# Rounding and subtracting weights in whole units of 2048 elements instead of halves, with a ring of three whole rounded units

### Which function is being tuned?

```python
h = _rmsnorm(x, norm_gain) @ w_in                       # 2048 -> u, z_a, q, k, v, z_b, g_a, g_b
y_ssm, h_re, h_im = _s5(u, ...)                         # complex associative scan over positions
o = _band_attention(q, k, v, rel_bias, attn_sinks)      # or _cached_attention for samples
g = jax.nn.gelu(y_ssm, approximate=False)
br_a = g * jax.nn.sigmoid(g @ w_glu + b_glu) * jax.nn.silu(z_a)
br_b = o * jax.nn.silu(z_b)
mixed = jax.nn.sigmoid(g_a) * (br_a @ w_out_a) + jax.nn.sigmoid(g_b) * (br_b @ w_out_b)
return x + mixed @ w_o
```

### Which lines change?

Rounding, subtraction and the counters between the three engines go by whole units: one ScalarE copy, one VectorE subtraction, one wait and one release on TensorE for each unit. The rounded tiles are three of 2048 elements in place of six of 1024, in the same memory. Stage 1 of a scan step now follows the unit's whole subtraction, directly before stage 2. The matmuls, the transfers and the raw ring of five stay.

```diff
-PART = UNIT // 2
-RAWS, HIS = 5, 6
+RAWS, HIS = 5, 3
...
-                    sy.wait_ge(w_used, 2 * (n - RAWS + 1))
+                    sy.wait_ge(w_used, n - RAWS + 1)
...
             def weights(n, h, c, width):
-                s = h * PART + c
-                return w_hi[(2 * n + h) % HIS][:, c:c + width], w_lo[n % RAWS][:, s:s + width]
+                s = h * (UNIT // 2) + c
+                return w_hi[n % HIS][:, s:s + width], w_lo[n % RAWS][:, s:s + width]
 
             def unit(n):
                 name, k4 = UNITS[n]
+                pe.wait_ge(w_split, n + 1)
                 for h in range(2):
-
-                    pe.wait_ge(w_split, 2 * n + h + 1)
...
-                        ins.then_inc(w_used, 1)
+                ins.then_inc(w_used, 1)
...
             def hi(n):
 
-                for h in range(2):
-                    if h == 0:
-                        act.wait_ge(w_loaded[n % RAWS], 16 * (n // RAWS + 1))
-                    i = 2 * n + h
-                    if i >= HIS:
-                        act.wait_ge(w_used, i - HIS + 1)
-                    A(w_hi[i % HIS][:], raw[n % RAWS][:, PART * h:PART * h + PART], ACT.Copy).then_inc(w_hi_done, 1)
+                act.wait_ge(w_loaded[n % RAWS], 16 * (n // RAWS + 1))
+                if n >= HIS:
+                    act.wait_ge(w_used, n - HIS + 1)
+                A(w_hi[n % HIS][:], raw[n % RAWS][:], ACT.Copy).then_inc(w_hi_done, 1)
...
             def lo(n):
 
-                for h in range(2):
-                    if h and n in between:
-                        between[n]()
-                    i = 2 * n + h
-                    c = slice(PART * h, PART * h + PART)
-                    dve.wait_ge(w_hi_done, i + 1)
-                    v.tensor_tensor(w_lo[n % RAWS][:, c], raw[n % RAWS][:, c], w_hi[i % HIS][:].bitcast(F32),
-                                    ALU.subtract).then_inc(w_split, 1)
+                dve.wait_ge(w_hi_done, n + 1)
+                v.tensor_tensor(w_lo[n % RAWS][:], raw[n % RAWS][:], w_hi[n % HIS][:].bitcast(F32),
+                                ALU.subtract).then_inc(w_split, 1)
...
                 put(n, lambda i=i: scan(i // STEP, i % STEP, 0))
-                between[n + 1] = lambda i=i: scan(i // STEP, i % STEP, 1)
-                put(n + 1, lambda i=i: scan(i // STEP, i % STEP, 2))
+                put(n + 1, lambda i=i: scan(i // STEP, i % STEP, 1), lambda i=i: scan(i // STEP, i % STEP, 2))
```

More of the change, by code:

```diff
@@ L136, in region @@
         top += -(-size // 8) * 8
-    for name, size in (("XA", 2 * KT * HALF), ("XB", 2 * KT * HALF), ("RAW", RAWS * UNIT), ("HI", HIS * PART),
+    for name, size in (("XA", 2 * KT * HALF), ("XB", 2 * KT * HALF), ("RAW", RAWS * UNIT), ("HI", HIS * UNIT),
                        ("PW", 2048), ("BST", 2048), ("ZB", W), ("BBAR", 1024), ("ZA", W), ("UB", 1056), ("VB", 1056),
@@ L154, in build @@
     w_lo = [at(f"w_lo{i}", place["RAW"] + UNIT * i, [P, UNIT], F32R) for i in range(RAWS)]
-    w_hi = [at(f"w_hi{i}", place["HI"] + PART * i, [P, PART], F32R) for i in range(HIS)]
+    w_hi = [at(f"w_hi{i}", place["HI"] + UNIT * i, [P, UNIT], F32R) for i in range(HIS)]
     pw = at("pw", place["PW"], [P, BP, 2, STEP, CH])
@@ L352, in _ @@
                 store_u(m)
-            pool.wait_ge(w_used, 2 * (last_unit("u7") + 1))
+            pool.wait_ge(w_used, last_unit("u7") + 1)
             nc.gpsimd.memset(bblk[:], 0.0).then_inc(blk_zeroed, 1)
@@ L664, in evac @@
                 g = GROUPS.index(name)
-                act.wait_ge(w_used, 2 * (last_unit(name) + 1))
+                act.wait_ge(w_used, last_unit(name) + 1)
                 b = bank_of(name)
@@ L892, in ts @@
                 st.inc(v.tensor_scalar(out, a, c1, c2, o1, o2) if o2 is not None else v.tensor_scalar(out, a, c1, None, o1))
-            between = {}
             def lo(n):
-                for h in range(2):
-                    if h and n in between:
-                        between[n]()
-                    i = 2 * n + h
-                    c = slice(PART * h, PART * h + PART)
-                    dve.wait_ge(w_hi_done, i + 1)
-                    v.tensor_tensor(w_lo[n % RAWS][:, c], raw[n % RAWS][:, c], w_hi[i % HIS][:].bitcast(F32),
-                                    ALU.subtract).then_inc(w_split, 1)
+                dve.wait_ge(w_hi_done, n + 1)
+                v.tensor_tensor(w_lo[n % RAWS][:], raw[n % RAWS][:], w_hi[n % HIS][:].bitcast(F32),
+                                ALU.subtract).then_inc(w_split, 1)
             def x_rest(h, i):
@@ L1074, in evac_u @@
             def evac_u(m):
-                dve.wait_ge(w_used, 2 * (last_unit("u%d" % m) + 1))
+                dve.wait_ge(w_used, last_unit("u%d" % m) + 1)
                 if m:
@@ L1252, in glu_bias @@
                 name = "gl%d" % i
-                dve.wait_ge(w_used, 2 * (last_unit(name) + 1))
+                dve.wait_ge(w_used, last_unit(name) + 1)
                 dve.wait_ge(late_loaded, 16)
@@ L1279, in mix @@
                     if name == "ob0":
-                        dve.wait_ge(w_used, 2 * (last_unit("gb3") + 1))
+                        dve.wait_ge(w_used, last_unit("gb3") + 1)
                     v.tensor_tensor(mixed_b[:, c], src, gb[:, c], ALU.mult).then_inc(g_free, 1)
```

### What does the profiler show before the change?

The page is one execution under the profiler, slowest core; times in us unless marked ns, Lnnn a source line. Parts: engine busy times, 40 slices in busy tenths (PEclk is TensorE's granted clock), DMA queues, the critical chain, the costliest instruction groups (busy, mean ns, idle before and its releaser), DMA issues.

```text
span 500.9 us, 6994 instructions; the slowest of 8 cores (494.2 to 500.9 us)
## 1 busy us (share of the span) xinstructions
PE 432.7 (86%) x2704; PEld 310.3 (62%) x2704; DVE 423.9 (85%) x714; ACT 292.1 (58%) x392; POOL 21.9 (4%) x42
## 2 busy tenths in 40 slices
PE   0559999989999999999979576887899889999884
PEld 0238788978989989876655243434465556556552
DVE  4899979984987867868899999999996989998772
ACT  3987684252551451548974569554666676756650
POOL 2000000010100000010300000000000000000000
PEclk9869999999999999999988899999999999999988
DMA  8999992687967656659964555587689999999960
GB/s 225 341 337 310 250 300 81 196 247 181 234 207 180 206 190 165 237 172 263 316 253 164 171 196 190 202 277 253 194 294 323 319 328 319 340 343 344 327 239 13
DMA packets 27152, 121.83 MB, mean 243 GB/s; under 512 B 11072, under 2 KB 11392, under 8 KB 13856
## 3 DMA queue, kind: packets, MB, share of 16 engines
q1 hardware_dynamic: 24688, 113.62, 70.3%
q0 software_dynamic: 2432, 7.78, 6.0%
HBM read 117.36 MB, written 4.01 MB: 242 GB/s over the span
## 4 chain that ended last, share of the span: by engine, by line
PE 46%; DVE 35%; DMA 12%; issue 3%; ACT 2%; SPq 1%; POOL 0%; DVEq 0%; ACTq 0%
PE ps L385 42%; DVE w_lo L904 17%; DMA raw<-in_wts 12%; DVE t L889 9%; DVE H L889 2%; PE ps L456 2%; PE ps L467 1%; ACT w_hi L645 1%; PE ps L507 1%; DVE sp_x L889 1%; DVE mixed_b L1285 1%; SPq L280 1%; DVE est L889 1%; DVE ga L1283 0%; PE ps L592 0%
## 5 line engine op out<-in xcount | busy, mean ns | idle before, releaser
L904 DVE TENSOR_TENSOR w_lo<-raw,w_hi 128x1024 fp32r<-128x1024 f32 x204 | 241.0, 1220 | 29.1 <-ACT w_hi L645 28.0
L645 ACT ACTIVATE w_hi<-raw 128x1024 fp32r<-128x1024 f32 x204 | 204.6, 1053 | 85.1 <-DMA raw<-in_wts 42.9
L385 PE MATMUL ps<-w_hi,x_hiB 128*80 128x512 f32 (+2 forms) x256 | 105.3, 411 | 49.9 <-DVE w_lo L904 49.9
L385 PE MATMUL ps<-w_hi,x_loB 128*80 128x512 f32 (+2 forms) x256 | 101.6, 397 | 0.0
L385 PE MATMUL ps<-w_lo,x_hiB 128*80 128x512 f32 (+2 forms) x256 | 101.3, 396 | 0.0
L385 PEld LDWEIGHTS ps<-w_hi,x_hiB 128*80 128x80 f32 (+1 forms) x256 | 40.5, 158 | 80.2 <-DVE w_lo L904 49.4
L385 PEld LDWEIGHTS ps<-w_lo,x_hiB 128*80 128x80 f32 (+1 forms) x256 | 40.5, 158 | 20.6 <-issue 3.5
L385 PEld LDWEIGHTS ps<-w_hi,x_loB 128*80 128x80 f32 (+1 forms) x256 | 40.7, 159 | 15.9 <-issue 2.7
L385 PE MATMUL ps<-x_hiA,w_hi 128*128 128x264 f32 x128 | 36.8, 288 | 1.4 <-DVE w_lo L904 1.4
L385 PE MATMUL ps<-x_loB,w_hi 128*128 128x264 f32 x128 | 36.6, 286 | 0.0
L385 PE MATMUL ps<-x_hiB,w_lo 128*128 128x264 f32 x128 | 36.5, 285 | 0.0
(11 more groups left out here) (338 smaller groups left out, 619.0 us busy)
## 6 DMA issues: line engine op xcount, KB each, us to landing
raw<-in_wts SPq DMA_DIRECT2D x102, 1024.0 KB, 8.1
x_rawB<-in_xB SPq DMA_DIRECT2D x4, 528.0 KB, 13.6
x_rawA<-in_xA SPq DMA_DIRECT2D x4, 528.0 KB, 25.8
u_scr<-ev POOLq DMA_DIRECT2D x8, 264.0 KB, 4.7
ub<-u_scr SPq DMA_DIRECT2D x32, 66.0 KB, 6.0
f_scr<-fsb POOLq DMA_DIRECT2D x1, 1024.0 KB, 12.7
cst<-in_c_in POOLq DMA_DIRECT2D x1, 1024.0 KB, 8.6
bias<-f_scr POOLq DMA_DIRECT2D x2, 384.0 KB, 6.8
```

What stands on the lines that cost most here:

```text
L385: ins = mm(out, l, r, start=first and i == 0, stop=last and i == 2)
L645: A(w_hi[i % HIS][:], raw[n % RAWS][:, PART * h:PART * h + PART], ACT.Copy).then_inc(w_hi_done, 1)
L904: v.tensor_tensor(w_lo[n % RAWS][:, c], raw[n % RAWS][:, c], w_hi[i % HIS][:].bitcast(F32), ALU.subtract).then_inc(w_split, 1)
```

### What were the times without the change?

| | before |
|---|---|
| time, median of 3 (us) | 502.51 (501.69 to 503.74) |
| span of the profiled execution (us) | 500.9 |
| PE busy | 432.7 us, 86% |
| DVE busy | 423.9 us, 85% |
| ACT busy | 292.1 us, 58% |
| DMA queue of the weights | 70.3% of 16 engines' span |
| chain that ended last | PE 46%, DVE 35%, DMA 12% |

### What happened to the run time?

Slower: a run takes 4.1% more time than it did.

The changed kernel takes 523.48 us (median; 521.52 to 524.47), the kernel before 502.38 us beside it: ratio 1.0412, 95% interval 1.0385 to 1.0440. It is slower by about 21 us. In the profiled executions of two kernels further down, the one in which only TensorE's start goes by whole units and the one in which its start and release do, two of the eight cores had a granted clock near 0.90 and the others 0.95 to 0.96; these were the longest of their four executions, and without them the two medians are 514.96 and 516.38 us.

A forecast was written before the change was run, and what follows sets the result against it. It took TensorE, then VectorE, then the transfers to bound successive stages. Terms of -1.5 (VectorE), +2 (TensorE), +1 (start) and +1.5 us (transfers) summed to +3 us: 505.5 us, range 501 to 512.

The forecast's parts named there:

- The transfer-bound stage, +1.5 us: 395 to 485 us: ring slots come free 1.4 us later, mostly hidden by early loads; 1 to 2 us lost.
- The TensorE stage, +2 us: 150 to 200 us: TensorE stalls about 0.5 us at each of four evacuation tasks, less at four others; 2 us lost.
- The start, +1 us: Kernel start: TensorE waits longer for its first units, which arrive whole; 1 us lost.
- The VectorE stage, -1.5 us: 255 to 395 us: whole subtractions give back 2 to 3 us, scan units lose most of theirs; gain about 1.5 us.
- The moved scan stage, +1.6 us: 16 units with a scan step: the step after step 1 waits for its result, about 0.1 us each.

### Why was the prediction wrong?

The prediction was 505.5 us with a range up to 512; the kernel took 523.48 us, 1.0412 of before. The direction was right, and so was the mechanism (added latency outweighs the work saved); its size was off by a factor of seven, 21 us in place of 3.

The main cause is the late start of each unit's matmuls. With TensorE alone made to wait for both halves of a unit, and all else as before, the kernel was slower by 2.3% (515.71 us beside 504.66), about half of the 4.1%; with only the subtraction cut in halves again, the changed kernel fell from 4.1% to 1.4% over before. The rest is the later hand-over of the whole copy to VectorE and the moved scan stage: moved alone it cost 0.4%, and the copy's part, about 0.9%, was not run alone: it is the 1.43% of the kernel with halved subtraction, less 0.16% for the release and 0.39% for the stage, with an uncertainty of half a per cent. The single parts needn't add up exactly. A part of the loss is TensorE's granted clock, which fell to half behind longer stops; no run changes it alone.

Point by point, with the lag behind the kernel before as the median of eight cores:

- **The transfer-bound stage, +1.5 us: this step failed, and it is the largest miss.** It said that loads are issued well ahead, so that the transfers hide a later release of a raw slot. From the first gating sigmoid at 403 us to the end the lag grew by 12 us, from 7.7 to 19.8. Cutting the last 32 units in halves again brought 1.0412 down to 1.0155. The step looked at slack in the ring of loads and at the DMA share of 0.98, and took from it that only loads could be delayed. But the stage also has a circle in fixed order: the last matmuls of an output group, two gating operations (0.70 and 0.69 us), the subtraction of a unit, its matmuls. By halves one turn is, as an estimate from these rows, 3.0 us of matmuls + 1.4 us of gating + 1.1 us for the first half, 5.5 us, since the second half is subtracted while the first matmuls run; VectorE's own 6.26 us for two units is longer and hides it. By whole units it is 3.0 + 1.4 + 2.2 us and 0.1 us between them, 6.7 us, and the trace has 6.68. The second circle goes through transposes and ScalarE's evacuation and adds the copy: 3.0 + 0.3 + 0.4 + 1.9 + 2.3 = 7.9 us, as the trace has it. Either turn covers two units, so it is 3.3 or 4.0 us a unit. A load of 1 MB at the 331 GB/s of this stage before takes 3.2 us, less than either, and the DMA share falls to 0.93 and 0.84.
- **How far the circles carry.** In the 46 us from the first gating sigmoid to the last evacuation of the mixed activations the changed kernel lost 6.1 and 6.5 us on the two cores whose clock stayed at 1.00, and 4.4 us with TensorE's late start alone. That is latency by itself. On the six others it lost 7.8 to 11.0 us: each fall of the clock to 0.50 for about 3.3 us leaves some 1.6 us of matmuls undone. The prediction had no term for this. The last 4 us of the lag, behind this stretch, were not taken apart.
- **The TensorE stage, +2 us: this step failed too, with 6.4 us between 73 and 230 us.** It was said that TensorE stands 0.5 us before units that ScalarE rounds behind an evacuation. The trace of the slowest core has 0.50, 0.63 and 0.63 us at the units at 134.5, 174.1 and 213.7 us, as forecast. What was missed is that this is not the only place: there TensorE also stood 0.83 us at 94.0 us and 2.46 us at 114.0 us (1.39 us before), where VectorE comes late out of its own tasks, and on seven of eight cores the second of these stops was followed by 3.3 us at a clock of 0.50, which cost some 1.6 us more. On the eighth, which kept its clock, the loss was 4.6 us against the median of the stretch before. With the subtraction in halves again and the copy left whole, the stage lost nothing (+1.0 at 73 us and at 230 us).
- **The start, +1 us: right as a median.** The lag at 73 us was 1.1 us. On the slowest core it is larger: after two of its waits TensorE goes on at 26.51 and 36.93 us in place of 23.18 and 33.70. Of the 3.3 us, 1.4 us is a load that landed later, which these runs don't explain; the rest is a whole copy and a whole subtraction in place of a half of each.
- **The VectorE stage, -1.5 us: not seen.** Between 230 and 403 us the lag went from 7.5 to 7.7 us. The forecast's own terms, 2 to 3 us less 16 times 0.1 us, give 0.4 to 1.4 us, not 1.5. The gain itself shows: with the subtraction in halves, and all else as in the changed kernel, this stretch took 176.1 us as a median (cores 173.7 to 177.9), and 173.6 with the whole subtraction (171.8 to 175.4); the kernel before took 173.8. So the whole subtraction gives back about 2.5 us there, and what uses it up again is left to the moved scan stage and the whole copy, which were not told apart in this stage. The Trainium skill, "Perfetto Trace Analysis", section Optimizing Scalar/DVE Operations, names both sides: grouping operations helps an engine that is saturated, and where an engine isn't saturated but makes others stand, "breaking up instructions may allow work to be completed sooner". The runs agree: the whole subtraction gained about 2.5 us in VectorE's stage, and with it in halves the kernel as a whole was faster (511.98 us in place of 523.48).
- **The moved scan stage, +1.6 us** (16 steps of 0.1 us): alone, it cost 2.0 us, 0.4%.
- **The ring of three whole tiles** was not in the sum as a term of its own, and it is a small one: release by whole units alone came to 1.0016.

The timeline of TensorE at the start, its second and third wait, the kernel before:

```profile
23.18 0.71 PE L385 MATMUL ps<-w_hi,x_hiB 128*80 128x512 f32 x1 [5.08 <-DVE w_lo L904]
33.70 0.71 PE L385 MATMUL ps<-w_hi,x_hiB 128*80 128x512 f32 x1 [5.62 <-DVE w_lo L904]
```

and the changed kernel:

```profile
26.51 0.71 PE L384 MATMUL ps<-w_hi,x_hiB 128*80 128x512 f32 x1 [6.38 <-DVE w_lo L890]
36.93 0.71 PE L384 MATMUL ps<-w_hi,x_hiB 128*80 128x512 f32 x1 [5.45 <-DVE w_lo L890]
```

Who waited for whom, in the changed kernel; the second line is the circle through ScalarE's evacuations (4.6 us in 2 waits before):

```profile
ACT w_hi L638 <- PE ps L384: 66.4, 21, 11.5
...
ACT mix_hi L804 <- PE ps L452: 12.5, 4, 4.4
```

That ScalarE waits longer for TensorE looks like a ring that is too short. It is a symptom: with the same release and the rest by halves this wait was 44.7 us, and 42.1 us before. TensorE was late, and ScalarE waited for it.

### What carries over to other kernels?

Before making a pipelined operation coarser, look for circles: places where an engine's next unit waits in fixed order behind work that itself needs the last unit's result. Add up one turn of each at the new grain and compare it with what fills the stage (here 6.68 and 7.91 us against 6.26 us for two units). Then look at the stops that this gives TensorE: one grew from 1.39 to 2.46 us, and behind it the clock fell to half for 3.3 us on seven of eight cores. A DMA share of 0.98 says what bounds a stage now, not how far the next bound is away. And a longer wait for a free buffer isn't yet a ring that is too short: change the release alone before you blame it.

### What did the runs show of the hardware?

The fixed cost that whole units save is small and steady. On VectorE the step from one subtraction to the next was 1.14 us for 1024 elements (2.36 us for two, 1.22 for one) and 2.21 us for 2048 (4.49 for two, 2.28 for one): 0.07 us saved a unit. The Trainium skill, "Vector Engine (DVE) Microarchitecture Reference", section 5.2 Measured stream behaviour on trn2, has about 75 ns for each instruction, and the trace agrees.

TensorE's granted clock moved with its stops. Between 73 and 230 us, a stop of 1.39 or 1.40 us left it at 1.00 on all eight cores of the kernel before; a stop of 2.46 us at the same place was followed by about 3.3 us at 0.50 on seven of eight cores, and by none on the eighth. From the first gating sigmoid to the last evacuation of the mixed activations the clock is 1.00 on all eight cores before, and on six of the changed kernel it falls one to three times; these six took 1.4 to 4.5 us longer than the two others. In the stage that VectorE fills it was 0.94 before and 0.90 after (mean, on the slowest core of each), although the lag grew by only 0.2 us there: TensorE doesn't set the time of that stage.
